# Other start addresses for operand tiles in on-chip memory: the fill rooms' offsets, and five padding tiles taken out

## What was changed

The five unused tiles go: one of 8 floats (32 bytes per partition) ahead of all the stages' tiles, and four of 16 floats (64 bytes) inside the tiles of two stages. All that is declared behind one of them moves down by so much. In the two rooms the stages begin at other floats: before, at 12, but for `rec`, which begins at 0; after, at 4 to 28, each a multiple of 4. The ring `raw`, `whi`, `wlo` and the tiles up to `rden` stay where they are.

```diff
         rden = sb("rden", [P, 4, 4])
-        sb("gap", [P, 8])
...
                 fpt = sb("fpt", [P, 2, 384], at=r1)
-                sb("gap_m", [P, 16], at=r1)
                 mhi = sb("mhi", [P, KT, T], F32R, at=r1)
                 mlo = sb("mlo", [P, KT, T], F32R, at=r1)
-                sb("gap_l", [P, 16], at=r1)
...
             gates = sb("gates", [P, 24, T], at=r4)
-            sb("gap_p", [P, 16], at=r4)
             phi = sb("phi", [P, 4, T], F32R, at=r4)
...
             olo = sb("olo", [P, 4, T], F32R, at=r4)
-            sb("gap_n", [P, 16], at=r4)
...
-        START = {"x": 12, "rec": 0, "h1": 12, "h2": 12, "x2": 12, "a": 12, "h4": 12}
+        START = {"x": 4, "rec": 8, "h1": 8, "h2": 12, "x2": 20, "a": 24, "h4": 28}
```

## What the kernel has to compute

```python
h = x                                                   # first block
proj = rmsnorm(h, norm_mix_g) @ w_in                    # forgetting attention, HGRN2
h = h + concat([fox_out, rec]) @ w_out
h = h + memory_cross_attention(rmsnorm(h, norm_x_g), mem_n, w_xq, w_xkv, w_xo)
h = h + square(relu(rmsnorm(h, norm_ff_g) @ w1)) @ w2
x = rmsnorm(h, final_norm_g)
proj = rms_norm(x, norm_mix_pre) @ w_in_2               # second block
mix = g0 * (a @ w_attn_branch) + g1 * (pool @ w_pool_branch) + g2 * (mem @ w_mem_branch)
x = x + rms_norm(mix @ w_out_2, norm_mix_post)
up = causal_depthwise_conv(rms_norm(x, norm_ffn_pre) @ w_up, conv_w, conv_b)
g, v = split(up)
x = x + rms_norm((gelu(g) * v) @ w_down, norm_ffn_post)
```

## Where the time went without the edit

| | before |
|---|---|
| time, median of three (lowest to highest) | 949.76 us (949.29 to 951.45) |
| time of the profiled execution | 949.76 us |
| its span in the trace | 948.0 us |
| TensorE matmul busy | 923.0 us (97%) |
| TensorE weight load busy | 848.5 us (89%) |
| VectorE busy | 580.1 us (61%) |
| ScalarE busy | 495.8 us (52%) |
| TensorE's share of the chain that ended last | 89% |
| granted TensorE clock, mean | 0.996 |

### One profiled run, no edit

One profiled execution on the slowest core, in us unless ns is written; L12 is line 12 of the kernel. 1 busy time (PEld: TensorE's weight loads), 2 busy tenths in 40 slices (PEclk: granted clock), 3 DMA queues, 4 the chain that ended last, 5 costly groups with the idle time before them and its releaser, 6 DMA issues.

```text
span 948.0 us, 16025 instructions
## 1 busy us (share of the span) xinstructions
PE 923.0 (97%) x6412; PEld 848.5 (89%) x6412; DVE 580.1 (61%) x762; ACT 495.8 (52%) x725; POOL 98.7 (10%) x148
## 2 busy tenths in 40 slices
PE   6999999999999999999989999999999999999997
PEld 6998988887987999988879989999999799999885
DVE  5674566654644766643455438867586588888643
ACT  5774645544653555433355446666544476666431
POOL 7202122200001000000031006001000200000000
PEclk9999999999999999999999999999999999999999
DMA  8865523224433666555536554454455467765631
GB/s 252 263 229 179 178 89 133 91 100 166 159 109 104 191 189 198 184 179 192 204 102 217 183 178 134 137 176 156 155 172 191 125 181 189 199 187 183 216 133 45
DMA packets 134802, 157.52 MB, mean 166 GB/s; under 512 B 3751, under 2 KB 113565, under 8 KB 134749
## 3 DMA queue, kind: packets, MB, share of 16 engines
q1 hardware_dynamic: 133085, 151.78, 50.2%
q0 software_dynamic: 1056, 3.93, 1.1%
q10 hardware_dynamic: 608, 1.06, 0.3%
HBM read 155.71 MB, written 1.05 MB: 165 GB/s over the span
## 4 chain that ended last, share of the span: by engine, by line
PE 89%; DVE 4%; ACT 2%; POOL 1%; issue 1%; DMA 1%; SPq 0%; DVEq 0%; POOLq 0%; ACTq 0%
PE tb L568 17%; PE tb L570 16%; PE tb L569 16%; PE acc L568 11%; PE acc L570 10%; PE acc L569 10%; PE tb L646 1%; DMA raw<-in_w_in 1%; PE acc L751 1%; ACT junk L1090 1%; DVE wlo L1486 1%; ACT whi L1063 1%; PE tb L843 0%; PE acc L956 0%; PE tb L825 0%
## 5 line engine op out<-in xcount | busy, mean ns | idle before, releaser
L1486 DVE TENSOR_TENSOR wlo<-raw,whi 128x2048 fp32r<-128x2048 f32 (+1 forms) x143 | 326.8, 2289 | 244.3 <-ACT whi L1063 244.2
L568 PE MATMUL tb<-xhi,whi 128*128 128x256 f32 x1256 | 353.6, 281 | 1.5 <-DVE xlo L1499 1.2
L570 PE MATMUL tb<-xhi,wlo 128*128 128x256 f32 x1256 | 352.8, 281 | 0.0
L569 PE MATMUL tb<-xlo,whi 128*128 128x256 f32 x1256 | 350.5, 279 | 0.0
L1063 ACT ACTIVATE whi<-raw 128x2048 fp32r<-128x2048 f32 (+1 forms) x143 | 272.2, 1909 | 138.9 <-PE acc L570 115.4
L568 PEld LDWEIGHTS tb<-xhi,whi 128*128 128x128 f32 x1256 | 237.7, 189 | 2.7 <-issue 2.1
L570 PEld LDWEIGHTS tb<-xhi,wlo 128*128 128x128 f32 x1256 | 236.7, 188 | 0.0
L569 PEld LDWEIGHTS tb<-xlo,whi 128*128 128x128 f32 x1256 | 236.2, 188 | 0.1
L466 POOL TENSOR_SCALAR rs<-ss 128x1 f32<-128x1 f32 x16 | 7.5, 472 | 414.9 <-ACT junk L1090 414.5
L568 PE MATMUL acc<-whi,hid_hi 128*128 128x512 f32 x128 | 50.6, 395 | 0.0
L570 PE MATMUL acc<-whi,hid_lo 128*128 128x512 f32 x128 | 50.5, 395 | 0.0
(11 more groups left out here) (330 smaller groups left out, 1409.1 us busy)
## 6 DMA issues: line engine op xcount, KB each, us to landing
raw<-in_w_in SPq DMA_DIRECT2D x42, 1024.0 KB, 5.1
raw<-in_w SPq DMA_DIRECT2D x32, 1024.0 KB, 5.2
raw<-in_w_up SPq DMA_DIRECT2D x44, 512.0 KB, 5.0
raw<-in_w_down SPq DMA_DIRECT2D x22, 512.0 KB, 4.1
raw<-in_w_xkv SPq DMA_DIRECT2D x8, 1024.0 KB, 5.3
raw<-in_w_out SPq DMA_DIRECT2D x8, 1024.0 KB, 4.9
raw<-in_w_mem_kv SPq DMA_DIRECT2D x4, 1024.0 KB, 5.1
raw<-in_w_xq SPq DMA_DIRECT2D x4, 1024.0 KB, 5.0
```

The lines of the kernel that those rows point to most:

```text
L568: pe.matmul(o, a_hi, b_hi, start=start, stop=False)
L569: pe.matmul(o, a_hi, b_lo, start=False, stop=False)
L570: return pe.matmul(o, a_lo, b_hi, start=False, stop=stop)
L1486: dve.tensor_tensor(wlo[:, n % RING, :m], raw[:, n % RING, :m], whi[:, n % RING, :m].bitcast(F32), ALU.subtract).then_inc(lo_ready, 1)
```

## Measured

Change in run time: +0.69%.

| | before | after |
|---|---|---|
| time, median of six (lowest to highest) | 950.53 us (949.23 to 951.45) | 955.38 us (954.55 to 961.01) |
| time of the profiled execution | 949.76 us | 956.69 us |
| its span | 948.0 us | 955.0 us |
| TensorE matmul busy | 923.0 us | 931.2 us |
| first matmul to last | 936.7 us | 943.6 us |

The ratio of after to before is 1.0069, with a 95% interval from 1.0045 to 1.0094. The forecast was no change, 949.8 us in a range up to 952.4.

A forecast was written before the change was run, and what follows sets the result against it. The prediction took TensorE to bound the kernel. It summed 3768 matmuls at 0 ns of change, some hundred fills at 0 to 2 ns (below 0.3 us) and no stall gained or lost to 949.8 us, range 947.6 to 952.4.

The forecast's parts named there:

- What bounds the kernel: Whole kernel: TensorE, matmuls busy 97% of the span, 89% of the chain; only instructions longer or shorter at new addresses change time.
- The sum, 3768 matmuls at 0 ns of change each: Matmuls reading xhi or xlo as moving operand: 0 ns change each; with fills at 0 to 2 ns, below 0.3 us.
- The loads of xhi, 186 to 193 ns whatever their start: Room as stationary operand: already read at starts 0 and 12, all 112 loads taking 186 to 193 ns.
- VectorE's fills of the low parts at the heads of the stages: Some hundred fills, 478 ns into xlo and 476 into mlo: each changes by 0 to 2 ns.
- The strongest way to the other side: Moving reads at new starts enter a slower class: 3 ns on each of 3768 matmuls, 11 us added; slower had chance 0.14.

## Looking back

### Why the prediction was wrong

**What bounds the kernel: right.** The prediction said that TensorE bounds the kernel, that no instruction, wait or order changes, and that a new time could only come from instructions that cost more at a new address. The loss did come out of TensorE's dense streams (unbroken runs of matmuls), in the large ones at a granted clock of 1.00 in both traces. But it came from the spacing of the instructions, not from their length.

**The sum, 3768 matmuls at 0 ns of change each: wrong, and this is the step that failed.** It took the mean duration of one matmul, 279 to 281 ns, as what a matmul costs, and saw that two tiles at different addresses agree within 1 ns. But neighbours overlap: a matmul with 256 columns lasts some 280 ns and the next one starts 114 to 120 ns after it. This distance from start to start, the pitch, is what a matmul costs in a stream. The trace of before already held what the durations hide: the second block's conv stage (up projection, 1056 matmuls) at 115.6 ns per matmul, the first block's up projection `w1` at 117.8, streams of 512 columns at 230.1 ns on the room (the tiles xhi and xlo) and at 232.4 on the hidden tile `hid_hi`. After the change the mean duration in the conv stage was 1.4 ns longer, with one of its three groups 3 ns shorter in the median, while the pitch rose by 2.2 ns and the stage by 2.3 us. The Trainium skill's page "TensorE: Matmul & The Clock Gate", section "Back-to-back issue gap", says of the spacing between matmuls, as against the latency of one: "This is what matters for sustained throughput." By that rule the starts were to be read and not the durations, and this trace agrees: 2.2 ns on 1056 matmuls make the conv stage's 2.3 us.

**The loads of xhi, 186 to 193 ns whatever their start: true, and no evidence.** A load runs beside the matmul ahead of it. With the room's operand as the stationary one, TensorE alone at work and the loads at 187 to 192 ns in both blocks, 48 matmuls of 512 columns had a pitch of 235.6 ns at start 4 and of 230.5 at start 12.

**VectorE's fills of the low parts at the heads of the stages, expected to change by 0 to 2 ns: right that they cost nothing.** They took 474 ns into mlo and 473 into xlo after, against 476 and 478, so both fell, the second by 5 ns.

**The strongest way to the other side, a new slower class and 3 ns on each of the 3768 matmuls that read the room with 256 columns: right in direction, wrong in its premise.** There are dearer pitches, but they weren't new: 115.6 and 117.8 ns were both in the trace of before. The dearer one came on part of the matmuls: about 2.2 ns on the 1056 of the conv stage and the 384 of `qd` and `kd` (the second block's query and key projections), 2.3 + 0.9 = 3.2 us in the profiled pair. What the prediction gave no term at all are the streams with 512 columns: 5.4 ns per matmul in the first block's `fv`, `gi` and `gg`, which read the room as the stationary operand, 1.9 on the hidden tile, 3.0 us in all.

**The main cause, then: the pitch of a stream depends on the relative place of the two tiles that TensorE reads at the same time, and the new places are dearer.** In the profiled pair, 6.9 us apart, the streams with 512 columns lost 3.0 us and those with 256 columns 4.8, of which 0.8 us came back between them. With the old starts alone put back the kernel took 952.51 us, with the padding (the five unused tiles) alone put back 953.80, against 949.75 of the kernel before in the same rounds; the ratios, 1.0034 for the missing padding and 1.0037 for the new starts, are about half of the whole loss each. With the whole layout moved by 32 bytes and all distances kept the kernel took 950.63 us, and the 512-column streams kept their times to within 0.01 us (hidden tile 89.01, down projection 61.11 against 61.12). With TensorE alone, nothing else at work, the pitch with 512 columns ran from 230.5 to 235.6 ns over eight starts of the room and repeated itself to 0.4 ns. For 512 columns that is shown, with one thing left open: with the padding put back the down projection ran at 233.3 ns instead of 232.4, its tile at its old place.

For 256 columns it is shown less tightly. The firmest case is the memory tile `mhi`, which the padding moves by 96 bytes: in five of its streams of 48 matmuls (a sixth met a lower clock in some traces) the pitch was 119.8 to 120.1 ns in both traces without the padding, whatever the starts, and 113.6 to 117.9 ns in the five traces with it. On the room a stream at start 12 takes one of two pitches, 115.5 or 117.8 ns, and which one changes from trace to trace with the same distances: the conv stage took 121.99 us in three of five traces and 124.33 in the other two. At the new starts of the conv stage and of the second block's projections only the dearer one was seen: conv stage 124.33 us in both traces, 0 of 32 short streams at 115.5 ns against 31 of 80 at start 12, and, in blocks of 48 matmuls added behind the last stage and each entered from a standstill, 0 of 72 against 2 of 24 at start 12. So the change took away a faster pitch that the old starts sometimes had, and how much of it a single execution loses is in part a matter of the draw: the profiled execution of before had the faster pitch in the conv stage and in `qd` and `kd`. What picks the pitch at start 12 stays open; a short wait of changing length ahead of the stream brought the faster one in only 2 of 24 blocks. Which part of the chip the two reads meet in isn't known from these runs, and moving the weights' ring alone wasn't tried.

### What to carry to other kernels

Read the cost of a dense TensorE stream from start to start, not from the mean duration of an instruction: first start, last start and count are enough, and the durations of a group can fall while its stream gets longer. In this kernel, whose TensorE hardly rests, the places of the two operands to each other were worth 0.3% (the padding or the starts alone) to 0.7% (both), so a tile added, taken out or resized ahead of them can move the time, and two versions that differ in layout can't be compared as if only their instructions differed. Sweep the start of one operand by 16 bytes, as here 230.5 to 235.6 ns, before giving a small gain or loss another reason.

### What the runs showed of the hardware that wasn't expected

- All starts tried were whole multiples of 16 bytes, and still differed by up to 5.1 ns per matmul. The Trainium skill's page "Advanced Engine Details and Errata", section "SBUF Cachelines", states cachelines of 16 bytes and full performance while accesses stay in the same one. By that alone one would expect all these starts to run alike; 230.5 against 235.6 ns with 512 columns shows that something else counts too, and the measurement decides.
- With 256 columns the stages' pitch mostly takes one of a few values about 2 ns apart: 113.7, 115.5, 117.8 and 119.9 ns (the first at the memory's key projection before, 119.9 there after). There are others: with the room's start swept, 118.2 to 118.7 ns at start 24 and twice 121.7 at 28. The conv stage's 1056 matmuls kept their pitch to the end in every trace.
- `w1`, which begins at float 12 in all seven traces, took 90.41 us in every one and never the faster pitch, while the conv stage with the same start took it three times in five.
- Executions of the kernel before ran from 945.49 to 952.63 us in the 25 runs beside the experiments. The draw between the two pitches is worth 2.3 us in the conv stage and 0.9 in `qd` and `kd`, and the profiled execution of before had the faster one in both. It may be part of this spread, and so may stretches at a granted clock of 0.50 such as the one of 3.41 us in the profiled execution of before; executions without a profile show neither.
